# A finer and reordered schedule of mixer steps around the first two gather tiles of a hybrid decoder layer

### What does this kernel compute?

```python
def token_mixers(xn, ...):
    proj = xn @ w_in
    gq, gk, gv, gg, ga, rq, rk, rv, rg = jnp.split(proj, split_points, axis=-1)
    log_a = jax.nn.log_sigmoid((ga @ gate_w2 + gate_b).astype(f32)) / GLA_GATE_TAU
    o_gla = from_chunks(head_rmsnorm(gla_chunked(q, k, v, log_a), gla_gain)) * silu(gg)
    rq4, rk4 = apply_rope(rq), apply_rope(rk * mask) * RET_DK ** -0.5
    o_ret = from_chunks(head_layernorm(retention_chunked(q, k, v, log_gamma), ret_gain, ret_bias)) * silu(rg)
    return jnp.concatenate([o_gla, o_ret], axis=-1) @ w_out

def peer(xn, w_q, subkeys, u, v):
    q = (xt @ w_q).reshape(t, PEER_HEADS, 2, PEER_DKEY // 2)
    s_top, i_top = lax.top_k(jnp.einsum('thcd,hcnd->thcn', q, subkeys), PEER_TOPK)
    cand = s_top[:, :, 0, :, None] + s_top[:, :, 1, None, :]
    best, pos = lax.top_k(cand.reshape(t, PEER_HEADS, 256), PEER_TOPK)
    idx = ...                                   # 128 expert indices for each token
    act = gelu(einsum('td,thkd->thk', xt, u[idx]))
    return einsum('thk,thkd->td', softmax(best) * act, v[idx])

h = h + token_mixers(rmsnorm(h, g1), ...)
h = h + peer(rmsnorm(h, g2), ...)
out = rmsnorm(h, final_gain)[:, 64:]
```

### Which lines change?

Every mixer step is cut finer: GLA has 23 steps instead of 16, retention 19 instead of 13, and a projection is made in quarters (two of eight pieces of the contraction) instead of halves. In GLA the q/k projection goes to bank 1 and the v and gate projections to bank 0, and the two key-value products of a tile are separate steps. Transposed x has two homes in turn, its own buffer and that of the final gain, which is loaded later. The head's last order is new and holds the search steps ("s"), the exponentials ("e", in two halves) and the publishing ("p") by name. In the PEER tiles 0 and 1 the steps are paced by tables of positions, all end by slot 121, and ScalarE, VectorE and SyncE do their part of a step one slot after TensorE; the places of the next tile's projection, queries, scores and publishing move by some slots.

```diff
-GLA_STEPS, RET_STEPS = 16, 13
+GLA_STEPS, RET_STEPS = 23, 19
-HEAD_ORDER = "gggrrggggrrggg" "rrr" "ggrgrgrgrgrr"
-LAST_ORDER = "gggrrggg" "qqqqqqqqq" "grr" "qqq" "qqqqqqqq" "q" "qqqqqqqq" "q" "ggrrgrggrgrgrgrgrr"
+HEAD_ORDER = "ggg" "rrrr" "gggg" "rrrr" "gggg" "rrrr" "gg" "r" "gggg" "r" "gg" "r" "g" "r" "g" "rg" "rg" "r"
+LAST_ORDER = ("ggg" "rrrr" "gggg" "rrrr" "q" "g" "qqqqqqqq" "ggg" "qq" "g" "q" "r" "qqqqqqqq" "r" "q"
+              "s" "qsssqsssqsssqsssqsssqsssqsssqsss" "r" "sss" "q" "e" "r" "g" "pp" "r" "ss" "gg" "sss" "g" "ss" "g" "ss" "r"
+              "sss" "gg" "ss" "r" "g" "sss" "r" "sss" "g" "sss" "r" "g" "ss" "r" "ss" "g" "r" "sssse" "pp")
+GLA_AT = (0, 0.7, 1.4, 3, 3.3, 4.3, 5.3, 7, 7.3, 8.3, 9.3, 10, 11, 12, 13, 14, 14.5, 15, 16, 17.5, 18.3, 19, 20)
+RET_AT = (0, 1, 2, 3, 4, 5, 6, 7, 8, 9, 10, 10.5, 11, 14, 15, 17.5, 18.5, 19, 20)
+ACT_BEHIND, DVE_BEHIND, SP_BEHIND = 1, 1, 1
...
+def paced(steps, tiles, last):
+
+    period = (last - steps[-1]) / (tiles - 1)
+    return dict(Counter(int(period * t + at) for t in range(tiles) for at in steps))
...
-WITH_GLA = Ahead(mix=4, out=range(6, 22, 2), residual=(23, 24), root=25, norm=27, rows=28,
-                 query=[*range(31, 47, 2), *range(49, 65, 2)], score=(47, 48, 65, 66), search=spread(57, range(49, 112)),
-                 exp=110, publish=114, streamed=True, mixing=spread(GLA_STEPS * 6, range(0, 126)))
-WITH_RET = Ahead(mix=18, out=range(20, 36, 2), residual=(37, 38), root=39, norm=41, rows=42,
-                 query=[*range(45, 61, 2), *range(63, 79, 2)], score=(61, 62, 79, 80), search=spread(57, range(63, 118)),
-                 exp=117, publish=121, streamed=True,
-                 mixing={**spread(RET_STEPS, range(0, 13)), **spread(RET_STEPS * 5, range(13, 114))})
+WITH_GLA = Ahead(mix=4, out=range(8, 24, 2), residual=(26, 27), root=28, norm=30, rows=32,
+                 query=[*range(36, 52, 2), *range(58, 74, 2)], score=(54, 55, 76, 77), search=spread(57, range(57, 115)),
+                 exp=117, publish=120, streamed=True, mixing=paced(GLA_AT, TILES - EARLY, 121), behind=2)
+WITH_RET = Ahead(mix=26, out=range(28, 44, 2), residual=(46, 47), root=48, norm=50, rows=52,
+                 query=[*range(56, 72, 2), *range(77, 93, 2)], score=(74, 75, 95, 96), search=spread(57, range(77, 121)),
+                 exp=122, publish=124, streamed=True, mixing=paced(RET_AT, TILES - EARLY, 121), behind=2)
...
+    def xT_of(t):
+        return gainf[:].rearrange("p (k i) -> p k i", i=P) if t % 2 else m["xT"][:]
...
-        def half_project(ps, w, src, half, skip=0):
-            for k in range(4 * half, 4 * half + 4):
+        def quarter_project(ps, w, src, quarter, skip=0):
+            for k in range(2 * quarter, 2 * quarter + 2):
...
-                pe.wait_ge(sem["S_new"], t)
-            half_project(bank[0], m["wgqk"], xT, 0, skip=q)
-            yield
-            half_project(bank[0], m["wgqk"], xT, 1, skip=q).then_inc(sem["gqk_ps"], 1)
+                pe.wait_ge(sem["S_mid"], t)
+            quarter_project(bank[1], m["wgqk"], xT, 0, skip=q)
+            yield
+            quarter_project(bank[1], m["wgqk"], xT, 1, skip=q)
             yield
...
-            half_project(bank[1], m["wgv"], xT, 0)
-            yield
-            half_project(bank[1], m["wgv"], xT, 1).then_inc(sem["gv_ps"], 1)
+            else:
+                pe.wait_ge(sem["S_new"], t)
+            quarter_project(bank[0], m["wgv"], xT, 0)
...
             A(ex[:], ex[:], ACT.Exp).then_inc(sem["ex"], PARTS)
+
+        def exponentials_of(parts):
+            act.wait_ge(sem["shifted"], parts[-1] + 1)
+            hs = slice(HP * parts[0], HP * (parts[-1] + 1))
+            A(ex[:, hs, :], ex[:, hs, :], ACT.Exp).then_inc(sem["ex"], len(parts))
...
         def copy_xT(t):
-            if t == 1:
+            if t == 2:
                 dve.wait_ge(sem["gv_ps"], 1)
                 dve.wait_ge(sem["rv_ps"], 1)
-            elif t > 1:
-                dve.wait_ge(sem["gg_ps"], t - 1)
+            elif t > 2:
+                dve.wait_ge(sem["gg_ps"], t - 2)
...
                     if mixing is not None:
-                        for _ in range(at.mixing.get(n, 0)):
+                        for _ in range(at.mixing.get(n - ACT_BEHIND, 0)):
                             next(mixing)
...
-            dve.wait_ge(sem["ex"], T + 1)
+            dve.wait_ge(sem["ex"], PARTS * T + part + 1)
...
                 if mixing is not None:
-                    for _ in range(at.mixing.get(n, 0)):
+                    for _ in range(at.mixing.get(n - DVE_BEHIND, 0)):
                         next(mixing)
```

More of the change, by code:

```diff
@@ L3 @@
 from contextlib import ExitStack
+from collections import Counter
 from itertools import chain
@@ L65, with __init__ @@
 class Ahead:
-    def __init__(self, mix, out, residual, root, norm, rows, query, score, search, exp, publish, streamed=False, mixing=()):
+    def __init__(self, mix, out, residual, root, norm, rows, query, score, search, exp, publish, streamed=False, mixing=(), behind=1):
         self.mix, self.root, self.norm, self.rows, self.exp, self.publish = mix, root, norm, rows, exp, publish
@@ L73, in __init__ @@
         self.score = {n: i for i, n in enumerate(score)}
-        self.search, self.streamed, self.mixing = search, streamed, mixing
+        self.search, self.streamed, self.mixing, self.behind = search, streamed, mixing, behind
     def use_of(self, c):
@@ L277, in rope_of, with xT_kept @@
         return ret_set(t)["rope"][:, t if t <= EARLY else t - EARLY - 1, :].unsqueeze(1)
+    def xT_of(t):
+        return gainf[:].rearrange("p (k i) -> p k i", i=P) if t % 2 else m["xT"][:]
+    def xT_kept(t):
+        return sem["xT_out"][t % 2], 16 * ((t - EARLY - 1) // 2 + 1)
     def xrow_in(t):
@@ L418, in _ @@
             streaming(1, n, WITH_GLA)
-            for _ in range(WITH_GLA.mixing.get(n, 0)):
+            for _ in range(WITH_GLA.mixing.get(n - SP_BEHIND, 0)):
                 t, k = EARLY + 1 + done // GLA_STEPS, done % GLA_STEPS
@@ L423, in _ @@
                     load_x(t + 3)
-                if k == 9 and t == TILES:
-                    sp.wait_ge(sem["gg_ps"], TILES)
+                if k == 5 and t == TILES:
+                    sp.wait_ge(sem["gqk_ps"], TILES + 1)
                     load_weights("wrqk", late, "w_late")
                     load_rows(EARLY + 1)
-                    load_ret_constants(late, EARLY + 1, TILES + 1)
[L429 to L433, removed]
+                    load_rows(EARLY + 2)
+                if k == 10 and t == TILES:
+                    sp.wait_ge(sem["gv_ps"], TILES + 1)
+                    load_weights("wrv", late, "w_late")
+                if k == 12 and t < TILES:
+                    keep_rows(t + 1)
+                if k == 18 and t == TILES - 1:
+                    sp.wait_ge(sem["gg_ps"], TILES - 1)
+                    sp.wait_ge(*xT_kept(TILES - 1))
+                    sp.dma_start(gainf[:], io["final_gain"].rearrange("(a d) -> a d", a=1).to_broadcast([P, D]))\
+                        .then_inc(sem["gainf_in"], 16)
+                if k == 18 and t == TILES:
+                    sp.wait_ge(sem["gg_ps"], TILES)
+                    load_weights("wrg", late, "w_late")
+                    load_ret_constants(late, EARLY + 1, TILES + 1)
+                if k == GLA_STEPS - 1:
                     store_gla(t)
+        assert done == GLA_STEPS * (TILES - EARLY)
         for c in range(CHUNK_BUFS):
@@ L443, in _ @@
             streaming(2, n, WITH_RET)
-            for _ in range(WITH_RET.mixing.get(n, 0)):
+            for _ in range(WITH_RET.mixing.get(n - SP_BEHIND, 0)):
                 t, k = EARLY + 1 + done // RET_STEPS, done % RET_STEPS
                 done += 1
-                if k == 6 and t + 2 <= TILES:
+                if k == 12 and t + 2 <= TILES:
                     load_rows(t + 2)
-                if k == 12:
+                if k == RET_STEPS - 1:
                     store_ret(t)
@@ L455, in _ @@
                         load_mixed(2)
+        assert done == RET_STEPS * (TILES - EARLY)
         sp.wait_ge(sem["rg_ps"], TILES)
@@ L528, in gla @@
             q = 256 if meta else 0
+            xT = xT_of(t)
             pe.wait_ge(sem["xT"], 2 * (t + 1))
@@ L571, in gla @@
             yield
-            pe.wait_ge(sem["gqk"], t + 1)
-            if not meta:
-                if t == 1:
-                    pe.wait_ge(sem["w_in"]["wgg"], 16)
-                half_project(bank[0], m["wgg"], xT, 0)
-            yield
-            if not meta:
-                half_project(bank[0], m["wgg"], xT, 1).then_inc(sem["gg_ps"], 1)
+            quarter_project(bank[0], m["wgv"], xT, 1)
+            yield
+            quarter_project(bank[0], m["wgv"], xT, 2)
+            yield
+            quarter_project(bank[0], m["wgv"], xT, 3).then_inc(sem["gv_ps"], 1)
+            yield
+            if t < TILES:
+                pe.wait_ge(sem["xn"], t + 2)
```

(130 more changed lines are left out.)

26 lines of the change are left out of this document (13 added, 13 removed).

### What did one profiled run look like?

One profiled execution on the slowest core, in us unless ns is written; L12 is line 12 of the kernel. 1 busy time (PEld: TensorE's weight loads), 2 busy tenths in 40 slices (PEclk: granted clock), 3 DMA queues, 4 the chain that ended last, 5 costly groups with the idle time before them and its releaser, 6 DMA issues.

```text
span 3260.8 us, 42129 instructions
## 1 busy us (share of the span) xinstructions
PE 2410.7 (74%) x12702; PEld 917.4 (28%) x12702; DVE 1913.0 (59%) x4600; ACT 1212.7 (37%) x3583; POOL 1258.2 (39%) x1092
## 2 busy tenths in 40 slices
PE   8975888777899775586678657866786678766666
PEld 4452354332334321141124111411141124111111
DVE  1255336664454666468656865686568656865554
ACT  3213544444443333333343334333433343333333
POOL 0001222222232223345444543455345544555554
PEclk9887999888999975797679778977797679776666
DMA  5135888789999779999999999999999999999997
GB/s 227 65 104 234 332 315 309 280 289 374 336 374 353 280 257 387 391 426 426 426 419 426 425 414 406 426 425 412 404 426 423 414 411 426 424 413 423 427 427 325
DMA packets 174258, 1180.59 MB, mean 362 GB/s; under 512 B 19089, under 2 KB 20258, under 8 KB 41650
## 3 DMA queue, kind: packets, MB, share of 16 engines
q0 software_dynamic: 147456, 1073.81, 81.3%
q1 hardware_dynamic: 26546, 103.74, 8.4%
HBM read 1165.94 MB, written 11.53 MB: 361 GB/s over the span
## 4 chain that ended last, share of the span: by engine, by line
DMA 37%; PE 33%; DVE 11%; issue 8%; ACT 7%; POOL 2%; SPq 2%; DVEq 0%; POOLq 0%; ACTq 0%
DMA rows<-in_peer_uv,idx_cur 34%; PE bank L807 12%; PE bank L516 10%; DVE rows L1422 4%; PE bank L733 3%; PE bank L757 3%; POOL rows L496 2%; ACT diag L1048 2%; ACT coef L1044 1%; DMA xn_next<-mixed_dram 1%; SPq L463 1%; ACT acts L1042 1%; DVE topi L1311 1%; PE bank L536 1%; SPq L465 1%
## 5 line engine op out<-in xcount | busy, mean ns | idle before, releaser
L807 PE MATMUL bank<-rows,diag 64*64 64x512 f32 x8192 | 1429.4, 783 | 746.6 <-ACT diag L1048 712.1
L496 POOL DMA_INDIRECT rows<-in_peer_uv,idx_cur x1024 | 1235.7, 1207 | 1685.7 <-PE bank L807 1408.7
L1422 DVE SCALAR_TENSOR_TENSOR rows<-rows,xn_cur 128x1024 f32<-128x1024 f32 x1024 | 1245.9, 1223 | 681.2 <-DMA rows<-in_peer_uv,idx_cur 679.4
L807 PEld LDWEIGHTS bank<-rows,diag 64*64 64x64 f32 x8192 | 282.6, 158 | 1723.1 <-issue 1710.9
L1042 ACT ACTIVATE acts<-dots 128x1 f32<-128x1 f32 x1024 | 206.6, 202 | 1427.8 <-DVE rows L1422 1398.1
L1048 ACT ACTIVATE diag<-cst,coef 128x64 f32<-128x64 f32 x1024 | 356.0, 348 | 98.5 <-ACT coef L1044 3.3
L1044 ACT ACTIVATE coef<-acts,g_cur 128x1 f32<-128x1 f32 x1024 | 301.4, 294 | 33.3
L757 PEld LDWEIGHTS bank<-xT_b,w_q 128*128 128x128 f32 x1280 | 157.2, 200 | 69.5 <-issue 61.4
L757 PE MATMUL bank<-xT_b,w_q 128*128 128x128 f32 x1280 | 172.7, 291 | 0.0
L485 POOL COPY idx_cur<-idx_next 128x16 uint32<-128x16 uint32 x64 | 22.3, 349 | 288.2 <-DVE idx_next L1389 263.4
L757 PE MATMUL bank<-xT_b,stream 128*128 128x128 f32 x768 | 109.0, 303 | 4.9 <-DMA stream<-in_peer_w_q 4.0
(11 more groups left out here) (210 smaller groups left out, 1737.7 us busy)
## 6 DMA issues: line engine op xcount, KB each, us to landing
stream<-in_peer_w_q SPq DMA_DIRECT2D x48, 512.0 KB, 6.0
rows<-in_peer_uv,idx_cur POOLq DMA_INDIRECT x1024, 14.4
stream<-in_w_out SPq DMA_DIRECT2D x24, 512.0 KB, 8.6
w_q<-in_peer_w_q SPq DMA_DIRECT2D x4, 2048.0 KB, 58.2
xrow<-in_x SPq DMA_DIRECT2D x8, 512.0 KB, 7.2
h_ring<-in_x SPq DMA_DIRECT2D x8, 512.0 KB, 8.0
xn_next<-mixed_dram SPq DMA_DIRECT2D x8, 512.0 KB, 9.0
out_dram<-h_ring SPq DMA_DIRECT2D x8, 512.0 KB, 9.3
```

The lines of the kernel that those rows point to most:

```text
L496: pool.indirect_dma_start(out=rows[:, n % RR, :], out_offset=None, in_=io["peer_uv"], in_offset=bass.IndirectOffsetOnAxis(ap=idx_cur[:, n: ...
L807: product = mm(o_ps[r][HALF * i:HALF * (i + 1), :], diag[toks, n % DR, :], rows[toks, n % RR, D + BANK * i:D + BANK * (i + 1)], start=(n = ...
L1422: V.scalar_tensor_tensor(rows[:, n % RR, 0:D], rows[:, n % RR, 0:D], 1.0, xn_cur[:], ALU.mult, ALU.mult, accum_out=dots[:, n:n + 1]).then_ ...
```

### How long did it take before?

| | |
|---|---|
| time, median of 3 runs | 3257.5 us (3256.8 to 3262.81) |
| profiled execution, own time | 3262.62 us |
| its span in the profile | 3260.8 us |
| TensorE matmul busy | 2410.7 us (74%) |
| VectorE busy | 1913.0 us (59%) |
| ScalarE busy | 1212.7 us (37%) |
| GpSimd busy | 1258.2 us (39%) |
| granted TensorE clock, mean | 0.814 |
| chain that ended last | DMA 37%, PE 33%, DVE 11%, issue 8%, ACT 7% |
| expert gathers (1024) | 1073.81 MB |

### Did it help?

New time over old: 0.952, so faster.

The changed kernel takes 3105.05 us (median of 4 runs, 3097.06 to 3106.63) against 3260.15 us for the kernel before beside it: the ratio is 0.952, 95% interval 0.9499 to 0.954, so 155 us less. The forecast was 3192 us with a range of 3125 to 3250: the direction was right, and the gain was more than twice what was forecast.

What follows compares the result with a forecast made beforehand. The prediction took TensorE as the limit in tiles 0 and 1 and DMA, at 1.00 share, from 1270 us on. Gains of 15 us (head) and 50 us (55 less 5, tiles) made 65 us, giving 3192 us, range 3125 to 3250.

Steps and rivals of the forecast that it cites:

- TensorE is the limit in tiles 0 and 1, and its idle time can be won; nothing is won from tile 2 on.: Tiles 0 and 1: TensorE busy 803 of 975 us, 172 us idle; from 1270 us on none of the change acts.
- A third of TensorE's 172 us of idle time, about 55 us.: Tiles 0 and 1: quarter projections and the later slot were to win about 55 us of TensorE's 172 us idle.
- Denser TensorE work may meet a lower granted clock.: Tiles 0 and 1: with gathers starved at each seam, this eats the gain, giving about 3285 us; chance of slower 0.12.
- Quarter projections shorten the wait of the row products.: Tiles 0 and 1: quarters leave row products waiting half as long; no size of its own, within the 55 us.
- About 15 us in the head.: Before the first gather: of 23.6 us in which VectorE idles between 195 and 295 us, about 15 won.
- About 5 us lost because the publishing moves to slots 120 and 124.: Tiles 0 and 1: some 5 us taken off the 55 us gain for publishing at slots 120 and 124.
- 15 + 50: The forecast sum: 15 us won in the head and 50 us in tiles 0 and 1, together 65 us.

### Why the gain was more than twice the forecast

The forecast was 65 us less, and the kernel took 155 us less. The main cause of the 155 us is the slot by which VectorE, ScalarE and SyncE do their part of a mixer step after TensorE. Put alone into the kernel before, it took the time from 3262.6 to 3138.5 us, 124 us less; taken out of the changed kernel, with the copies of the next tile's products one slot behind instead of two, it gave 84 us back (3189.2 us). With VectorE alone one slot later the kernel before took 3162.0 us, 98 us less, so the larger part of the effect is VectorE's. The rest of the change without the later slot brought 73 us, about 20 of them in the head.

How it works: in the kernel before, an engine came to its part of a step in the slot in which TensorE did the matmuls of the same step, and stood until they were done. Behind it in the same queue stood the next row's dot product or diagonal, so TensorE, after the projection and one row product, had nothing to do. The trace shows it on ScalarE: it idled 1.92 us at a gate while its next input lay ready, and TensorE then idled 2.04 us for the diagonal. On VectorE the sum shows it: in the two gather tiles with mixer steps its idle time that a result of ScalarE or TensorE ended was 426 us before, 312 us with VectorE alone one slot later, 288 us with all three engines later and 220 us in the whole change. One slot later TensorE has had a slot's time to make the result, and its waits for the diagonal in the two tiles fell from 187 to 122 us with VectorE alone later, to 100 us with all three, and to 80 us in the whole change.

The forecast step by step:

- *TensorE is the limit in tiles 0 and 1, and its idle time can be won; nothing is won from tile 2 on.* Right, but for a small loss behind them: the two tiles went from 982.7 to 836.1 us, the rest from 1984.0 to 1992.9.
- *A third of TensorE's 172 us of idle time, about 55 us.* This term failed: 108 of 176 us went, 61%. The forecast named the right mechanism, results found ready by the later slot, but gave no working for the third. The waits that a same-slot coupling makes were in the trace and could have been summed: VectorE's 426 us for ScalarE and TensorE, and ScalarE's 214 us for TensorE, of which 16.8 at the gate, 26.7 at q/k and 23.1 at v in tile 0 for TensorE's projection of the same slot.
- *Denser TensorE work may meet a lower granted clock.* This was named as the danger, and the sum put TensorE's busy time as unchanged, since no matmul is removed. This failed too: the busy time of the two tiles fell by 39 us, from 806.5 to 767.8 (some 6 us of it are matmuls that moved into the head and tile 2), and the granted clock rose from 0.91 and 0.87 to 0.95 and 0.95. With the later slot alone, where the tiles hold the same matmuls as before, the busy time fell by the same 39 us: in tile 0 by 6.0% while the clock went from 0.91 to 0.96, in tile 1 by 3.6% while it went from 0.87 to 0.90.
- *Quarter projections shorten the wait of the row products.* The forecast named them first and gave no share. They are worth 12.7 us (3117.7 us with halves put back), and TensorE's waits for the diagonal were not longer with halves (68 us against 80). An even spread in place of the position tables cost 8 us (3113.3).
- *About 15 us in the head.* Close, though no working was given for the 15: the head became 19.5 us shorter. It took 272 to 276 us in all four profiled kernels with the new order, and 293 to 302 us in the four with the old one. From 195 us to the start of tile 0 VectorE idled 23.6 us before and 8.9 us after, 14.7 us less, and did 4.3 us less work there. Which part of the head's change did it (the order, the named search steps, the second home of transposed x) was not run apart.
- *About 5 us lost because the publishing moves to slots 120 and 124.* A loss is there, nearly twice this size and in another place: tile 2 took 363.0 us instead of 353.7. It is not a slower stage but work left over from the tile ahead: tile 2 moved 151.3 MB at 417 GB/s after and 147.7 MB at 418 GB/s before, and the 3.6 MB more are, as an estimate from these, 8.6 of the 9.3 us. With the new layout of tile 1 in the kernel with the later slot, tile 1 gained 13 us and tile 2 lost 7. Whether the later publishing or the later end of the steps leaves these transfers over was not separated.

Sum of what was measured, from the profiles: 19.5 in the head, 71.3 and 75.3 in the tiles, less 8.9 behind them, 157.2 us. The forecast had 15 + 50. Of the 92 us that it missed, 53 are idle time of TensorE, 39 its busy time and 4.5 the head; the loss behind the tiles was 4 us larger.

What stays open: in tile 1 the later slot alone leaves 24 us of the change's gain. The layout of tile 1 accounts for 13 of them, of which 7 came back in tile 2. For the other 11 no cause is shown: halves in place of quarters and the even spread each cost only about 1 us in that tile, and the finer retention steps and the copies two slots behind were not run apart. By kind, half of the 24 us is idle time of TensorE (52.3 to 40.6 us) and half its busy time (377.4 to 365.1 us, at a granted clock of 0.90 and 0.95). The parts also don't add: the later slot is worth 124 us in the old order and 84 us in the new one, so the new order by itself already avoids part of the waits (TensorE's for the diagonal are 148.5 us in it without the later slot, against 187 us before).

### What carries over to other kernels?

Where several engines walk one list of slots in program order, let the engine that consumes a result do so one slot after the engine that makes it: a change of four loop indices took 124 us off by itself here, and all the finer cutting and placing without it 73 us. When such a schedule is judged from a profile, sum for each consumer the waits that a producer in the same slot ends, and look at what stands behind them in the queue, rather than taking a share of the bottleneck's idle time. And don't take TensorE's busy time as fixed when its idle time shrinks: here 108 us less idle time went with 39 us less busy time.

### What did the runs show of the hardware?

Where the schedule left TensorE less idle time, the granted clock was higher. In tile 1 it was 0.87 with 89 us of idle time before, 0.90 with 52 us with the later slot alone, and 0.95 with 41 us after. In the kernel before, two neighbouring stretches of tile 0 and one a little later:
```profile
625.00:640.00 15.00, 5.72 (x35) 1.93 (x38) 11.77 (x42) 6.68 (x15) 4.02 (x3) 0.68 0.69 239
640.00:655.00 15.00, 14.99 (x64) 5.60 (x56) 9.77 (x29) 7.55 (x18) 3.14 (x3) 0.86 0.69 235
...
670.00:685.00 15.00, 14.24 (x65) 5.22 (x64) 9.29 (x27) 9.71 (x22) 5.02 (x4) 1.00 0.77 265
```
TensorE was busy only 5.72 of 15 us, at a granted clock of 0.68, a mean of the low level (1.2 GHz) and the high one (2.4 GHz). In the next 15 us it was busy all the time, but still at 0.86, and from 670 us at 1.00. Over tiles 0 and 1 the mean row-product matmul took 697 ns before, 657 ns with the later slot alone and 644 ns after (the lines are of before and after):
```profile
L807 PE MATMUL bank<-rows,diag 64*64 64x512 f32 x2040 | 315.7, 697 | 187.1 <-ACT diag L1048 186.5
```
```profile
L860 PE MATMUL bank<-rows,diag 64*64 64x512 f32 x2036 | 287.8, 644 | 80.8 <-ACT diag L1118 80.4
```
The Trainium skill, page "TensorE: Matmul & The Clock Gate", section "HAM oscillation — how this bites in real kernels", describes work that starts at the low clock after each wait. The trace agrees in direction. It is no strict rule of proportion: with the later slot taken out again tile 0 had 63 us of TensorE idle and still a granted clock of 0.95, like the changed kernel with 28 us. Nor does the clock settle the busy time alone: with halves in place of quarters it was no higher (0.95 and 0.93), but the busy time of the two tiles was 758.1 us, 10 us less than in the changed kernel.
